# Hybrid decoder step on one core: feed-forward head with five early column pairs, forms split one by one, later splits and own slots for the second half

**Profile.** One profiled execution on the slowest core, in us unless ns is written; L12 is line 12 of the kernel. 1 busy time (PEld: TensorE's weight loads), 2 busy tenths in 40 slices (PEclk: granted clock), 3 DMA queues, 4 the chain that ended last, 5 costly groups with the idle time before them and its releaser, 6 DMA issues. The chain is left out here.

```text
span 1753.0 us, 25294 instructions
## 1 busy us (share of the span) xinstructions
PE 1628.2 (93%) x9681; PEld 1372.6 (78%) x9681; DVE 970.2 (55%) x1375; ACT 727.0 (41%) x1419; POOL 256.0 (15%) x331
## 2 busy tenths in 40 slices
PE   7999999998989999999986999999999979997895
PEld 7988888788779889998874777777777757765784
DVE  3578879985546654344378655555555552224323
ACT  4556667764345453333365222222233332224221
POOL 2114325333001212122223000000000000001001
PEclk9999999999989999999998999999999989998998
DMA  6533234235458443534451222222222353245422
GB/s 189 126 109 88 73 109 97 91 103 180 117 152 230 133 120 99 179 121 153 147 176 65 73 73 76 94 83 73 73 72 73 109 177 87 79 150 163 150 87 72
DMA packets 260953, 202.47 MB, mean 115 GB/s; under 512 B 34003, under 2 KB 241983, under 8 KB 259410
## 3 DMA queue, kind: packets, MB, share of 16 engines
q1 hardware_dynamic: 256226, 184.07, 34.9%
q0 software_dynamic: 4608, 16.78, 2.7%
HBM read 175.51 MB, written 26.32 MB: 115 GB/s over the span
## 5 line engine op out<-in xcount | busy, mean ns | idle before, releaser
L980 PE MATMUL bank<-next_hi,panel_hi 128*128 128x384 f32 (+1 forms) x432 | 150.0, 347 | 2.2 <-DVE panel_lo L744 1.3
L3039 DVE TENSOR_TENSOR ring_lo<-f_raw_d,ring_hi 128x512 fp32r<-128x512 f32 (+1 forms) x96 | 61.4, 646 | 158.9 <-ACT ring_hi L2855 158.9
L980 PE MATMUL bank<-next_lo,panel_hi 128*128 128x384 f32 (+1 forms) x432 | 139.8, 324 | 0.0
L980 PE MATMUL bank<-next_hi,panel_lo 128*128 128x384 f32 (+1 forms) x432 | 139.8, 324 | 0.0
L2277 DVE TENSOR_TENSOR panel_lo<-panel_raw,panel_hi 128x1024 fp32r<-128x1024 f32 x62 | 80.9, 1306 | 101.5 <-ACT panel_hi L2168 101.4
L2855 ACT ACTIVATE ring_hi<-f_raw_d 128x512 fp32r<-128x512 f32 (+1 forms) x96 | 56.8, 595 | 158.4 <-PE f_bank L3238 158.4
L2800 POOL TENSOR_SCALAR f_stpost<-f_stpost 128x1 f32<-128x1 f32 x12 | 2.3, 194 | 779.5 <-ACT f_sq_out L2962 772.6
L744 DVE TENSOR_TENSOR panel_lo<-panel_raw,panel_hi 128x1024 fp32r<-128x1024 f32 x65 | 83.7, 1288 | 58.6 <-ACT panel_hi L558 58.4
L2847 ACT ACTIVATE ring_hi<-f_T 128x512 fp32r<-128x512 f32 x88 | 55.5, 632 | 118.7 <-PE f_bank L3200 115.3
L558 ACT ACTIVATE panel_hi<-panel_raw 128x1024 fp32r<-128x1024 f32 x66 | 69.9, 1060 | 68.0 <-PE bank L980 65.2
L2414 PE MATMUL b_bank<-next_hi,panel_hi 128*128 128x384 f32 x256 | 93.4, 365 | 2.3 <-ACT xm L1468 2.3
(11 more groups left out here) (598 smaller groups left out, 4501.6 us busy)
## 6 DMA issues: line engine op xcount, KB each, us to landing
panel_raw<-w_in SPq DMA_DIRECT2D x108, 256.0 KB, 3.3
f_raw_d<-w_down SPq DMA_DIRECT2D x32, 512.0 KB, 3.9
panel_raw<-w_xq SPq DMA_DIRECT2D x24, 512.0 KB, 3.9
panel_raw<-w_xo SPq DMA_DIRECT2D x24, 512.0 KB, 4.1
f_raw<-w_gate SPq DMA_DIRECT2D x11, 1024.0 KB, 5.3
f_raw<-w_up SPq DMA_DIRECT2D x11, 1024.0 KB
a_rows<-f_sg SPq DMA_DIRECT2D x11, 1024.0 KB, 3.9
f_held<-a_rows SPq DMA_DIRECT2D x22, 512.0 KB, 5.2
```

The costliest lines, as they stand in the source:

```text
L980: mm_ = pe.matmul(bank[s2][:, 0:w], a[:, s2, k, :], b[:, k, 0:w], start=(k == 0 and m == 0), stop=(k == KT - 1 and m == 2))
L3039: dve.tensor_tensor(ring_lo[:, s, 0:kt], raw_d[u // 2 % 4][:, kt * (c % 2):kt * (c % 2) + kt], ring_hi[:, s, 0:kt].bitcast(F32), ALU.subtr ...
```

**Starting point.**

| | us |
|---|---|
| median of 3 runs | 1754.7 |
| the profiled execution, its own time | 1754.7 |
| its span in the profile | 1753.0 |
| TensorE (PE) busy | 1628.2 (93%) |
| VectorE (DVE) busy | 970.2 (55%) |
| ScalarE (ACT) busy | 727.0 (41%) |
| GpSimd (POOL) busy | 256.0 (15%) |

**Task.**

```python
x = x + rmsnorm(mix, p['g_mix_post'])
c = cross_attend(rmsnorm(x, p['g_x_pre']), mem_k, mem_v, p['w_xq'], p['w_xo'])
x = x + rmsnorm(c, p['g_x_post'])
hf = rmsnorm(x, p['g_ffn_pre'])
f = (jax.nn.silu(hf @ p['w_gate']) * (hf @ p['w_up'])) @ p['w_down']
x = x + rmsnorm(f, p['g_ffn_post'])
```

**Modification.** EARLY goes from 4 to 5, and the order of the early products is written out. The task lists of the head are reordered: norms of tiles 4 and 5 first, and the five forms no longer row tile by row tile but form by form, in halves of 256 columns, over twelve steps. The unsplit sums stand in the place of the later low parts (`full`). The splits of the first half go to one a step, and columns 9 and 10 are split from the on-chip tile `sg`. The second half has nine slots of its own (`next`), filled while the first half runs. Three `xrow` slots stand in place of two, and the row tiles of the first half are finished at units 2, 3, 4, 5, 8 of the second, not at 0, 1, 3, 5, 7.

```diff
 def ffn_hi_first(u):
-    act.wait_ge(first_full[0], 16)
-    act.activation(F["ring_hi"][:, u], F["first"](0)[:, 4 * u:4 * u + 4], ACT.Copy).then_inc(S["hi_done"], 1)
+    act.wait_ge(first_full[u], 16)
+    act.activation(F["ring_hi"][:, u], F["first"](u)[:, 0:4], ACT.Copy).then_inc(S["hi_done"], 1)
...
-EARLY = 4
+EARLY = 5
-SEQUENCE = [(p, q) for p in range(EARLY) for q in ("P1", "P2")]
+SEQUENCE = [(0, "P1"), (1, "P1"), (0, "P2"), (1, "P2"), (2, "P1"), (3, "P1"), (2, "P2"), (4, "P1"), (3, "P2"), (4, "P2")]
...
-POST_AT = {6 * KT + a: q for q, a in enumerate((0, 1, 3, 5, 7))}
-NORMS = (4, 6, 5, 8, 7)
-TURNS = (4, 6, 5, 8, 7)
+POST_AT = {6 * KT + a: q for q, a in enumerate((2, 3, 4, 5, 8))}
+NORMS = (4, 5, 6, 7, 8)
+TURNS = (4, 5, 6, 8, 7)
 HEAD = {
-    0: (("weight", 2), ("weight", 3), ("post", 6), ("post", 7), ("norm", 4)),
-    1: (("weight", 4),),
-    2: (("post", 8), ("weight", 5), ("norm", 6)),
-    3: (("turn", 4), ("weight", 6), ("norm", 5), ("form", 4)),
-    4: (("turn", 6), ("weight", 7), ("norm", 8)),
-    5: (("turn", 5), ("form", 6), ("norm", 7)),
-    6: (("form", 5), ("turn", 8)),
-    7: (("turn", 7), ("form", 7), ("weight", 8), ("weight", 9), ("weight", 10)),
+    0: (("norm", 4), ("norm", 5), ("weight", 2), ("post", 6), ("weight", 3), ("post", 7)),
+    1: (("weight", 4),),
+    2: (("turn", 4), ("norm", 6), ("weight", 5)),
+    3: (("post", 8), ("weight", 6), ("s2", 4), ("s4", 4)),
+    4: (("turn", 5), ("norm", 7), ("s2", 5), ("s4", 5)),
+    5: (("norm", 8), ("turn", 6), ("form", ("S2", 0)), ("s2", 6), ("s4", 6)),
+    6: (("turn", 8), ("weight", 7), ("weight", 8), ("form", ("S3", 0)), ("weight", 9)),
+    7: (("turn", 7), ("s2", 7), ("s4", 7), ("weight", 10), ("form", ("S2", 1))),
+    8: (("form", ("S3", 1)), ("weight", 11)),
+    9: (("form", ("S1", 0)), ("form", ("S1", 1)), ("weight", 12)),
+    10: (("form", ("A22", 0)), ("form", ("A22", 1))),
+    11: (("form", ("S4", 0)), ("form", ("S4", 1))),
 }
...
-        held = at("held", [P, 3, 2, 512], OTL)
+        held_at_0 = [at(f"held{n}", [P, 2, 512], OTL + 4 * D * n) for n in range(3)]
+        held_at_1 = [at(f"next{n}", [P, 2, 512], o) for n, o in enumerate((OTL, OTL + 4 * D, OTL + 8 * D, HN, TMP, R2 + 8 * D, RAW + 16 * D, 4 * D, 12 * D))]
+        held = lambda h, i: (held_at_1[i] if h else held_at_0[i % 3])[:] if i < 9 else sg[i % 2][:].rearrange("p (e h) n -> p h e n", h=2)[:, h]
...
+        first_split = {LAST[0] + 1: (0, 1), LAST[1] + 1: (2,), LAST[2] + 1: (3,), LAST[3] + 1: (4,), LAST[4] + 1: (5,), LAST[5] + 1: (6,), LAST[6] + 1: (7,),
+                       NG + 1: (8,), NG + 2: (9,), NG + 3: (10,)}
+        next_split = {}
         for i in range(PAIRS // 2):
-            split_at.setdefault(held_free(1, i) - NG, []).append(i)
+            next_split.setdefault(held_free(1, i) + 1, []).append(i)
...
+            after(sp, "lo_done", AT[0, "P2"])
             load_first(2)
-            after(sp, "lo_done", 3)
+            after(sp, "lo_done", AT[1, "P2"])
             load_first(3)
...
+            after(sp, "lo_done", AT[2, "P2"])
+            load_first(4)
...
-            for n in range(4, 48):
+            for n in range(4, 24):
                 load_down(n)
-                if n == 20:
-                    for i in range(3):
-                        load_held(1, i)
...
+                if n >= 6 and n % 2 == 0 and n < 24:
+                    load_next((n - 6) // 2)
...
 def form_lo(which):
+    n, part = which
+    cols = slice(256 * part, 256 * part + 256)
+    after(dve, "fhi_done", FORMS.index(which))
...
-    for m, n in enumerate(FORM_ORDER):
-        after(dve, "fhi_done", 5 * i + m)
-        src = a22[:, i % 2] if n == "A22" else s_at[n][:]
-        dve.tensor_tensor(form[n][1][:, :, cols], src, form[n][0][:, :, cols].bitcast(F32), ALU.subtract).then_inc(S["flo_done"], 1)
+    dve.tensor_tensor(form[n][1][:, :, cols], full[n][:, :, cols], form[n][0][:, :, cols].bitcast(F32), ALU.subtract)\
+        .then_inc(S["flo_done"], 1)
...
 def product(n):
...
-        after(pe, "flo_done", 15 + FORM_ORDER.index(FORM_OF[q]))
+        after(pe, "flo_done", FORMS.index((FORM_OF[q], 1)))
```

More of the change, by code:

```diff
@@ L2601, in build_ffn @@
         form["A12"] = (F["A_hi"][:, 4:8], F["A_lo"][:, 4:8])
[L2602 to L2606, removed]
+        junk = at("junk", [P, D], SPARE)
+        full = {n: at(n + "full", [P, 4, 512], two[1]) for n, two in places.items()}
+        t1 = {p: at(f"t1_{p}", [P, 512], o) for p, o in enumerate((GAP, RAW + 20 * D, OTL + 4 * D, OTL + 6 * D, OTL + 10 * D))}
         t1_of = lambda p: t1[p if p < EARLY else 0]
-        early = {1: at("c11_1", [P, 512], OTL + 2 * D), 2: at("c11_2", [P, 512], OTL + 6 * D), 3: at("c11_3", [P, 512], XF + 8 * D)}
+        early = {p: at(f"c11_{p}", [P, 512], o) for p, o in enumerate((OTL, OTL + 2 * D, OTL + 8 * D, XF + 8 * D))}
         ring_hi, ring_lo, first = F["ring_hi"], F["ring_lo"], F["first"]
@@ L2627, in build_ffn @@
         ys = at("ys", [P, D], SHARED + 16 * D)
-        xrow = [at(f"xrow{n}", [P, D], RAW + 8 * D + 4 * D * n) for n in range(2)]
+        xrow = [at(f"xrow{n}", [P, D], OTL + 4 * D * n) for n in range(3)]
         sq_out, scaled = at("sq_out", [P, D], HN), at("scaled", [P, D], TMP)
@@ L2640, in build_ffn @@
         held_full = [sem(f"held_full{n}") for n in range(3)]
-        xrow_full = [sem(f"xrow_full{n}") for n in range(2)]
-        y_stored = [sem(f"y_stored{n}") for n in range(2)]
+        next_full = [sem(f"next_full{n}") for n in range(9)]
+        xrow_full = [sem(f"xrow_full{n}") for n in range(3)]
+        y_stored = [sem(f"y_stored{n}") for n in range(3)]
         a_stored = [sem(f"a_stored{n}") for n in range(2)]
@@ L2670, in place_free, with square_before, splits @@
                 after(pe, "fs_done", 2 * form_at(u) + 1)
-        form_at = lambda t: [u for u in NORMS if u < 8].index(t)
+        form_at = lambda t: t - 4
         def head(s, do):
-            for what, i in HEAD[s]:
+            for what, i in HEAD.get(s, ()):
                 do[what](i)
+        def square_before(eng, what, t):
+            n = SQUARES.index((what, t)) - 1
+            if n >= 0:
+                was, u = SQUARES[n]
+                after(eng, *(("postsq", u - 6) if was == "post" else ("presq", NORMS.index(u))))
         def held_at(i):
             return chunk[i // 2], slice(2 * (i % 2), 2 * (i % 2) + 2)
-        split_at = {}
+        LAST = [AT[PAIRS - 1, q] for q in PRODUCTS]
+        first_split = {LAST[0] + 1: (0, 1), LAST[1] + 1: (2,), LAST[2] + 1: (3,), LAST[3] + 1: (4,), LAST[4] + 1: (5,), LAST[5] + 1: (6,), LAST[6] + 1: (7,),
+                       NG + 1: (8,), NG + 2: (9,), NG + 3: (10,)}
+        next_split = {}
         for i in range(PAIRS // 2):
-            split_at.setdefault(held_free(1, i) - NG, []).append(i)
+            next_split.setdefault(held_free(1, i) + 1, []).append(i)
+        def splits(s, split):
+            for i in first_split.get(s, ()):
+                split(0, i)
+            for i in next_split.get(s, ()):
+                split(1, i)
         scope = ExitStack()
@@ L2700, in store_hidden, with load_held, load_next @@
                 sp.dma_start(F["a_rows"][i], sg[i % 2][:]).then_inc(a_stored[i % 2], 16)
-            def load_held(h, i):
-                x = PAIRS // 2 * h + i
-                after(sp, "alo_done", x - 3)
+            def load_held(i):
+                after(sp, "alo_done", i - 3)
                 sp.wait_ge(a_stored[i % 2], 16 * (i // 2 + 1))
-                sp.dma_start(held[:, x % 3], F["a_rows"][i].rearrange("p (e h) n -> p h e n", h=2)[:, h]).then_inc(held_full[x % 3], 16)
+                sp.dma_start(held(0, i), F["a_rows"][i].rearrange("p (e h) n -> p h e n", h=2)[:, 0]).then_inc(held_full[i % 3], 16)
+            def load_next(i):
+                if i < 3:
+                    after(sp, "alo_done", 6 + i)
+                elif i > 6:
+                    after(sp, "alo_done", 10)
+                    after(sp, "prod_done", last_of(PAIRS - 1))
+                sp.dma_start(held(1, i), F["a_rows"][i].rearrange("p (e h) n -> p h e n", h=2)[:, 1]).then_inc(next_full[i], 16)
             def load_down(n):
@@ L2750, in _ @@
             for i in range(3):
-                load_held(0, i)
+                load_held(i)
             load_down(0)
             load_down(1)
-            for i in range(3, 10):
-                load_held(0, i)
+            for i in range(3, 9):
+                load_held(i)
             load_down(2)
@@ L2758, in _ @@
             store_hidden(PAIRS // 2 - 1)
-            load_held(0, 10)
             for x in x_stored:
                 sp.wait_ge(x, 48)
-            for q in range(2):
-                load_rows(q)
-            for n in range(4, 48):
+            for n in range(4, 24):
                 load_down(n)
-                if n == 20:
-                    for i in range(3):
-                        load_held(1, i)
[L2769 to L2776, removed]
```

(131 more changed lines are left out.)

44 lines of the change are left out of this document (22 added, 22 removed).

**Estimate beforehand.** TensorE was taken to bound the kernel, with the change acting on four seams where it stands idle. Gains of 14, 9, 14 and 3 us, together 40, took 1754.7 to about 1715 us, range 1703 to 1731.

**Outcome.** Faster: a run takes 2.9% less time than it did.

The changed kernel takes 1703.7 us (median of 4 runs, 1701.1 to 1705.2) against 1754.3 us (median of 4 runs; the 1754.7 above is of 3), a ratio of 0.971 with a 95% interval of 0.969 to 0.972: faster by about 51 us.

A forecast was written before the change was run, and what follows sets the result against it.

The forecast's parts named there:

- Head: First products of the feed-forward: TensorE, about 20 us idle, waits for VectorE; new order and fewer, larger subtractions give 14 us back.
- First split: Hand-over to the down projection: waits of 4.8 and 5.8 us behind reloaded hidden columns; one split a step, 9 us back.
- Second half: Down projection's second half: TensorE idle 14.3 us while reloads hold ScalarE; eleven own sources remove this, 14 us back.
- End: Last row tile's add stands behind a store and a reload; a third slot moves the reload one tile earlier, 3 us back.
- The way to a slower end: New head: column loads and norms hold ScalarE and VectorE, second-half reloads stretch weight loads; about 1762 us, slower 0.04.

**Why the prediction was right, and where its sizes were off.**

The main cause of the measured gain is that ScalarE and VectorE, which work in order, no longer stand in front of a reload while the next weight waits behind them. Some 42 of the 53.6 us between the two profiled spans lie where such reloads stood: 14.4 us at the first splits, where gate and up hand over to the down projection, 23.3 us in the second half of the down projection and 4.2 us at the end. The rebuilt head, from the feed-forward's first transposes to the end of the sixth column pair's small product for the sample rows, gives 10.9 us. Runs that put parts back isolated 35.6 of the 42 us: with the second half's splits put back on three shared, late-loaded slots and the row tiles' transposes put back to their early places, that half took 150.2 us in place of 134.0 us; with two row slots in place of three, that half and the end together took 9.8 us more; with the first splits put back to two a step, the stretch of the first splits took 6.7 us more, and with the last two columns reloaded the time up to the end of the first half grew by 2.9 us. They were not all put back in one kernel.

The forecast of 1715 us, 40 us faster, named all four places: the head, the first splits, the second half and the end. Three sizes fell short, by 15.9 us together, and one was 3.1 us too large; the measured 1703.7 us lies within the range of 1703 to 1731 us by 0.7 us, which is in part luck. At the first splits, in the second half and at the end the mechanism was the one forecast; in the head it was so only in part.

- Head, forecast 14 us, measured 10.9. Putting back the old head alone (four early pairs, the old task order) made this stretch 8.9 us longer, so most of the gain is the head's own. The forecast took VectorE for what TensorE waits for here. The waits that went were for ScalarE's evictions, its copies of a finished product out of its bank (f_t): 7.9 us before, 1.5 us after, 8.8 us with the old head put back. TensorE's waits for VectorE hardly moved: 11.9 us before, 11.7 us after, 10.8 us with the old head put back. The three lines are of the kernel before, the changed kernel and the old head put back (who waited for whom, us in total, times, longest).

```profile
PE f_bank L3200 <- ACT f_t L2923: 7.9, 4, 2.8
PE f_bank L3243 <- ACT f_t L2948: 1.5, 1, 1.5
PE f_bank L3221 <- ACT f_t L2946: 8.8, 4, 2.8
```

VectorE had a part in them at one remove: before, the eviction that ended the wait of 2.8 us at 927.3 us stood on ScalarE behind a norm, and the norm had waited 3.1 us for VectorE. All waits together fell by 6.6 us; the rest of the 10.9 us is, by difference, time at a low clock. What was mis-sized is what stays: TensorE still waits 3.9 us for the normalised sample tile and 4.7 us ahead of the first column pair's block product P7, which follows P6. VectorE's timeline of the changed kernel shows the second: P6's last matmul ends at 956.1 us, but its output add (f_u) stands behind two weights' low parts (ring_lo) and the low parts of A22, which only later products need.

```profile
955.98 1.52 DVE L3061 TENSOR_TENSOR ring_lo<-f_T,ring_hi 128x512 fp32r<-128x512 f32 x2
957.75 2.36 DVE L3121 TENSOR_TENSOR f_A22lo<-f_A22full,f_A22hi 128x1024 fp32r<-128x1024 f32 x2 [0.25 <-ACT f_A22hi L2938]
960.03 0.68 DVE L3133 TENSOR_TENSOR f_u<-f_t,f_bank 128x512 f32<-128x512 f32 x1
```

```profile
936.81 1.11 PE L3300 MATMUL f_pair<-ident,f_hn 128*128 128x128 f32 x8 [3.89 <-DVE f_hn L3100]
...
960.77 0.79 PE L3243 MATMUL f_bank<-f_S3hi,ring_hi 128*128 128x512 f32 x1 [4.67 <-DVE f_u L3133]
```

- First split, forecast 9 us, measured 14.4. I expected three refilled slots to leave waits. They left none: with one split a step the last column pair takes 22.6 us, measured between the small products that sum the sample rows, against 21.3 us for a steady pair, and 29.2 us before. TensorE's waits in this stretch fell from 11.6 to 1.0 us; the other 3.8 us are, by difference, the low clock that went with them: it was 0.72 from 1419 to 1425 us before, and is 1.00 in every 6 us window from 1383 to 1419 us now.
- Second half, forecast 14 us for the one long wait, measured 23.3. The step that failed is taking the longest wait for the whole of the loss. TensorE's waits in this half fell from 20.6 to 3.0 us, 17.6 us, and the other 5.7 us are, by difference, time at a low clock. Beside the 14.3 us, TensorE stood twice more before, 3.2 and 3.1 us, for weights whose low parts were behind VectorE's waits of 19.2 us for reloaded rows. The clock was 0.55 from 1588 to 1594 us, behind the long wait, close to its lower level of 1.2 GHz. The third row slot was priced for the end alone; with two slots again this half took 5.7 us more, 3.9 us of them in waits. The later places of the transposes show no gain of their own: with the early places put back alone TensorE's waits in this half were 2.8 us against 3.0, and its 1.4 us more go with a clock of 0.72 against 1.00 behind the longest wait.
- End, forecast 3 us, measured 4.2; with the third row slot alone taken away the end took 4.1 us more, so the mechanism is right and the size nearly so.

The way to a slower end that I named, column loads and norms holding the new head, did not come about. ScalarE does wait 2.5 and 1.5 us for the later column loads, but TensorE is busy throughout from 910 to 930 us, at a clock of 0.83 and then 1.00.

The Trainium skill, "Perfetto Trace Analysis", section "Optimization Strategy", advises finding the gaps on the engine in question, seeing what blocks it and making that start sooner. The traces here agree: the gains lay at such gaps, and the steady stretches of 319.7 and 129.2 us did not move.

**What to carry to other kernels.**

A load that an in-order engine must wait for does not cost its own wait only; it holds every weight and eviction queued behind it, and a slot that is freed late makes the load late. Give the second pass its own slots in space that has fallen free and load them while the first pass runs, and pace conversions at what the consumer uses up per step. When pricing such a seam, add to the longest wait the low-clock time behind it, where a trace shows it, and the smaller waits of the same kind further on, and look at what an in-order engine has ahead of each result that the busy engine needs next.

**What the runs showed of the hardware.**

A low-part subtraction of the same size on VectorE took 1.40 to 1.41 us (A22) and 1.75 to 1.78 us (S1) in the old head, and 0.68 us (S3, S2, S4), the same for all four row tiles. The slow ones lie over GpSimd's sums: in the first tile they begin at 932.74 and 934.07 us, and GpSimd works from 932.31 to 935.29 us. In the new head a subtraction of twice the size took 1.93 us at 937.78 us, during GpSimd's sums, and 1.21 us at 941.94 us, after them.

```profile
937.78 1.93 DVE L3121 TENSOR_TENSOR f_S2lo<-f_S2full,f_S2hi 128x1024 fp32r<-128x1024 f32 x1
...
941.94 1.21 DVE L3121 TENSOR_TENSOR f_S3lo<-f_S3full,f_S3hi 128x1024 fp32r<-128x1024 f32 x1
```

The Trainium skill, "SBUF — State Buffer", section "SBUF: two separate sides", says that a VectorE operation with two SBUF inputs and a GpSimd operation that reads SBUF hold their shared port pair in turn, each for its whole instruction. The trace agrees in direction; no run here took the GpSimd sums away, so the cause is argued and not shown.

A wait of about 3 us on TensorE was followed by a low clock in some kernels and not in others. In the second half of the down projection TensorE had one wait of more than 0.3 us in each of three kernels: 2.96 us in the changed kernel, 2.59 us with the transposes early, 2.90 us with the last two columns reloaded. The first 6 us behind it, in this order (us, busy and count of PE, PEld, DVE, ACT, POOL; clock, DMA share, GB/s):

```profile
1587.50:1593.50 6.00, 5.98 (x26) 4.85 (x27) 2.28 (x4) 0.55 (x2) 0.00 (x0) 1.00 0.66 182
1587.00:1593.00 6.00, 6.00 (x19) 4.83 (x20) 2.43 (x4) 1.11 (x2) 0.00 (x0) 0.72 0.52 176
1591.00:1597.00 6.00, 5.96 (x14) 4.79 (x15) 1.74 (x3) 0.41 (x1) 0.00 (x0) 0.51 0.63 197
```

That half took 134.0, 135.4 and 136.6 us. So a difference of up to 2.6 us between stretches of single executions can be the clock alone; whether another execution of the same kernel would have the same clock there, no trace shows.

The stretch ahead of the feed-forward differs too: the feed-forward's first transposes began between 909.1 and 911.5 us in eight profiled executions, and at 917.0 us in the one with the old head put back. All four executions of that kernel took between 1715.7 and 1718.3 us, so the late start is not likely to be a chance of one; its cause is open. Differences of a few microseconds are therefore read from stretches here, not from whole times.
